# Router column groups, choice by counts, later second weights and filler products in a two-layer mixer and expert kernel

## Chip, core and metric

The kernel runs on one core of a Trainium2 chip. Its engines are named as the profile names them: PE (TensorE, matrix products), DVE (VectorE), ACT (ScalarE), POOL (GpSimd) and SP (SyncE, which issues most DMAs). The metric is the device time of one execution in microseconds (us), the median of several runs. TensorE runs at one of two clock levels, 2.4 GHz or half of it; the profile's granted clock is given as a share of the full level.

## The reference, cut to what matters

The model has two layers over 512 tokens of width 1024, all in float32. A layer has four mixers (block attention, a state space scan, an mLSTM and a latent attention) whose outputs are projected and added to the stream, and then an expert stage:

```python
def hier_moe(x, w_group, b_group, w_router, b_router, w_gate, w_up, w_down):
    t = x.reshape(bsz * s, d)
    g_prob = jax.nn.softmax((t @ w_group) + b_group, axis=-1)
    g_w, g_idx = lax.top_k(g_prob, 1)
    e_logits = ((t @ w_router) + b_router).reshape(n_tok, 4, 4)
    e_logits = jnp.take_along_axis(e_logits, idx, axis=1)[:, 0]
    e_w, e_idx = lax.top_k(jax.nn.softmax(e_logits, axis=-1), 2)
    e_w = e_w / jnp.sum(e_w, axis=-1, keepdims=True)
    ...
    hid = jax.nn.silu(t @ w_gate[e]) * (t @ w_up[e])
    return sum over the chosen e of (hid * combine[:, e]) @ w_down[e]
```

Each token picks one of 4 groups and two of the group's 4 experts. A final norm follows the second layer.

## The kernel before

The program is hand-ordered: each engine has its own list of instructions, and semaphores that count an engine's steps (`vector.at("h2")` is the count at which VectorE has done the step named h2) tie them together. A stage is a block; it ends in a barrier that every engine joins once its own instructions are through, and a second barrier clears the stage's semaphores (L204).

**Setup.** The four token tiles of the input are loaded, normed one by one (ScalarE squares and takes the root, VectorE takes the inverse and scales, L219 to L230), and tables of sines and small constants are made. TensorE has nothing here.

**Mixers.** `schedule()` is one list of operations, and each engine walks it and does its own part. TensorE first transposes the 32 pieces of the normed tokens into eight banks (`norm`, L442). ScalarE rounds each to a high part (hT_hi), VectorE takes the rest (hT_lo). Then the input projections come, unit by unit of 128 columns: small, x0, x1, B0, B1, C0, C1, mq0 and so on. A unit's weights lie in a ring that SP fills; ScalarE writes their high part (`hi`, two halves a unit, for the unit after next), POOL their low part (L1121), and TensorE does three products for each of eight row tiles (high x high, high x low, low x high). ScalarE copies a finished unit from its bank, VectorE does the four-tap convolution of the first ten units (L906, L909), ScalarE the silu. The gate rows (softplus, cumulative sums) are one chain on VectorE between the convolutions of x0 and x1; ScalarE's exponential of the last of them, `gates_c`, stands in the list behind the projection of x1, ahead of the silu of x0. A transposed projection (mv0) needs the low parts of two units. The scores of the four mixers and the output projection (`out`) follow; there VectorE adds the result to the stream, and the norm for the experts runs tile by tile.

**Experts** (`route_and_experts`). TensorE transposes the 32 pieces again (L1297); ScalarE and VectorE copy even and odd banks to h2T. The router is eight products with 20 columns of weights into one bank (w_rt), copied by ScalarE to logitsT and transposed to token rows (L1307). VectorE then chooses: the function `first_max` finds the largest of four values, the first one at a tie, in five dependent operations; it runs for the groups, then for the chosen group's experts, then for those without the best. From `chosen`, TensorE counts places by triangular products, and for the first experts VectorE compares places with a row of numbers (`match`), TensorE finds the token numbers (`find`), VectorE writes them as an index, and POOL gathers 128 token rows from DRAM (xe, three buffers). SP loads gate and up weights in two halves (w_gu, four experts deep) and down weights (w_down, three deep): those of experts 0 and 1 ahead, the others from the landing of the first gather on. For an expert TensorE turns the gathered rows (`turn`, L1333), does 24 gate and up products with split weights (ScalarE's high part L1396, VectorE's low part L1524), and the down product one expert later. At the end of an expert SP stores its rows.

**Combine.** POOL gathers each token's two result rows (eight gathers, L1709), VectorE adds them with their weights (L1718, L1721) and scales the tile before by its inverse norm (L230), ScalarE takes squares and roots. A barrier of its own stands between the stage for overflowing experts, which the inputs never enter, and this one.

## Time and profile before

| | us |
|---|---|
| median of 3 runs | 1154.15 (1151.58 to 1158.09) |
| the profiled execution | 1150.7 |
| its span, first to last instruction | 1149.0 |
| TensorE busy in the span | 978.7 (85%) |
| VectorE, ScalarE, POOL busy | 654.0, 518.8, 246.6 |
| mean granted TensorE clock | 0.945 |
| setup, up to TensorE's first transpose | 19.7 |
| layer 0's expert stage, first transpose to last down product | 350.9 to 550.4 |
| layer 1's first transpose | 578.4 |

All times of the rows further down are counted from the start of the span. A row of the order of time gives the start, the time from the first to the last instruction that it merges (x4 is four of them), engine, line, operation, output and inputs, and in brackets how long the engine was idle before and what ended that. A busy TensorE is not TensorE at its peak, as its products are pipelined: two float32 records of 512 columns overlap, so their distance counts and not their length.

### The profile page before, as it was taken

How to read it: one execution, taken by the hardware profiler on the slowest of the kernel's cores; microseconds unless marked ns; L12 is line 12 of the kernel's file. 1: busy time of each engine (PE TensorE's matmuls, PEld its weight loads, DVE VectorE, ACT ScalarE, POOL GpSimd, SP SyncE). 2: the span in 40 equal slices, each digit the busy share in tenths (PEclk: the TensorE clock that was granted, in tenths of full speed). 3: DMA queues.
4: the chain of work that ended last, by engine and by line, in shares of the span. 5: the costliest groups of instructions: out<-in, count | busy, mean ns of one | idle time of the engine just before them, and what ended most of it. 6: DMA issues, size and time to landing. Idle time of an engine off the chain costs nothing. (4 is left out here: it accounts for less than half of the span.)

```text
span 1149.0 us, 12028 instructions
## 1 busy us (share of the span) xinstructions
PE 978.7 (85%) x4264; PEld 674.6 (59%) x4265; DVE 654.0 (57%) x963; ACT 518.8 (45%) x886; POOL 246.6 (21%) x188
## 2 busy tenths in 40 slices
PE   2999999998995699999189999999979849999960
PEld 2787676564563576666067876664546526677730
DVE  5795245444424677776459833556362357777736
ACT  5536433536213356564264463445451126655522
POOL 1454223206000211010244331430320010111001
PEclk9999999999997799999689999999999869999985
DMA  5427112201207899994562731211030289999925
GB/s 184 185 89 276 40 42 81 79 1 35 94 1 295 322 347 414 414 419 169 183 226 74 239 104 42 74 44 67 1 129 1 90 327 356 408 413 409 359 75 219
DMA packets 50782, 210.42 MB, mean 183 GB/s; under 512 B 4256, under 2 KB 18848, under 8 KB 34336
## 3 DMA queue, kind: packets, MB, share of 16 engines
q1 hardware_dynamic: 43808, 184.45, 41.8%
q0 software_dynamic: 6912, 25.17, 5.9%
q8 instruction: 36, 0.59, 0.2%
q14 instruction: 26, 0.21, 0.1%
HBM read 171.85 MB, written 37.75 MB: 182 GB/s over the span
## 5 line engine op out<-in xcount | busy, mean ns | idle before, releaser
L1524 DVE TENSOR_TENSOR gu_lo<-w_gu,gu_hi 128x2048 fp32r<-128x2048 f32 x64 | 146.5, 2291 | 85.8 <-ACT gu_hi L1396 85.8
L1121 POOL TENSOR_TENSOR w_lo<-ring,w_hi 128x512 fp32r<-128x512 f32 x104 | 139.2, 1350 | 241.1 <-ACT w_hi L693 241.1
L431 PE MATMUL bank<-hT_hi,w_hi 128*128 128x512 f32 x416 | 172.0, 414 | 11.2 <-ACT conv L693 5.5
L431 PE MATMUL bank<-hT_hi,w_lo 128*128 128x512 f32 x416 | 162.8, 391 | 0.0
L431 PE MATMUL bank<-hT_lo,w_hi 128*128 128x512 f32 x416 | 162.8, 391 | 0.0
L1396 ACT ACTIVATE gu_hi<-w_gu 128x2048 fp32r<-128x2048 f32 x64 | 122.3, 1913 | 73.1 <-PE bank L1293 73.1
L1293 PE MATMUL bank<-w_down,hidT 128*128 128x512 f32 x256 | 115.4, 593 | 1.5 <-ACT hidT L1421 1.5
L1293 PE MATMUL bank<-gu_hi,xT_hi 128*128 128x512 f32 x256 | 104.7, 409 | 6.5 <-DVE xT_lo L1529 6.4
L1284 POOL DMA_INDIRECT xe<-h,idx x32 | 41.8, 1305 | 294.9 <-DVE ye L1591 212.1
L1293 PE MATMUL bank<-gu_hi,xT_lo 128*128 128x512 f32 x256 | 101.1, 395 | 0.0
L1293 PE MATMUL bank<-gu_lo,xT_hi 128*128 128x512 f32 x256 | 101.0, 394 | 0.0
L431 PEld LDWEIGHTS bank<-hT_hi,w_hi 128*128 128x128 f32 x416 | 78.5, 189 | 34.6 <-issue 9.2
L431 PEld LDWEIGHTS bank<-hT_lo,w_hi 128*128 128x128 f32 x416 | 78.6, 189 | 18.9 <-issue 3.8
L431 PEld LDWEIGHTS bank<-hT_hi,w_lo 128*128 128x128 f32 x416 | 78.5, 189 | 17.0
L693 ACT ACTIVATE w_hi<-ring 128x512 fp32r<-128x512 f32 x104 | 63.8, 627 | 26.4 <-PE bank L431 23.9
L1293 PEld LDWEIGHTS bank<-w_down,hidT 128*128 128x128 f32 x256 | 46.3, 190 | 48.0 <-issue 45.9
L431 PE MATMUL bank<-arena 128*64 128x512 f32 (+3 forms) x192 | 62.4, 465 | 7.8 <-DVE arena L1064 3.3
L909 DVE SCALAR_TENSOR_TENSOR conv<-raw,par,conv 128x512 f32<-128x512 f32 x60 | 66.6, 1111 | 2.1
L1293 PEld LDWEIGHTS bank<-gu_hi,xT_hi 128*128 128x128 f32 x256 | 48.9, 191 | 18.2 <-DVE xT_lo L1529 8.2
L693 ACT ACTIVATE arena<-bank 128x256 f32<-128x256 f32 (+2 forms) x60 | 30.2, 510 | 60.7 <-PE bank L583 50.0
L1293 PEld LDWEIGHTS bank<-gu_hi,xT_lo 128*128 128x128 f32 x256 | 48.8, 191 | 10.8
L1293 PEld LDWEIGHTS bank<-gu_lo,xT_hi 128*128 128x128 f32 x256 | 49.1, 192 | 9.3
(247 smaller groups left out, 1592.1 us busy)
## 6 DMA issues: line engine op xcount, KB each, us to landing
w_gu<-in_w_moe SPq DMA_DIRECT2D x64, 1024.0 KB, 11.1
w_down<-in_w_moe SPq DMA_DIRECT2D x32, 1024.0 KB, 7.9
ring<-in_w_in SPq DMA_DIRECT2D x24, 1024.0 KB, 4.9
y<-ye SPq DMA_DIRECT2D x32, 512.0 KB, 6.8
y<-zeros SPq DMA_DIRECT2D x2, 5120.0 KB, 20.5
residual<-arena SPq DMA_DIRECT2D x2, 2048.0 KB, 11.8
ring<-in_w_out SPq DMA_DIRECT2D x4, 1024.0 KB, 4.8
arena<-residual SPq DMA_DIRECT2D x2, 2048.0 KB, 8.0
```

The costliest lines, as they stand in the source:

```text
L431: return pe.matmul(out, lhsT, rhs, start=start, stop=stop, skip_group_check=True)
L693: act.activation(out, src, func, **kw).then_inc(scalar.done, scalar.step(name))
L909: ins = dve.scalar_tensor_tensor(cv[name], src(j), pcol("conv_w", 4 * n + j), cv[name], ALU.mult, ALU.add)
L1121: pool.tensor_tensor(w_lo[:, n % 2, HALF[part], :], ring[:, slot % 2, HALF[part], at:at + P], w_hi[:, n % 2, HALF[part], :].bitcast(F32), ...
L1284: pool.indirect_dma_start(xe[:, at, :], None, A["h2"], bass.IndirectOffsetOnAxis(ap=idx1[:, at:at + 1], axis=0)).then_inc(xe_in[at], 16)
L1293: return pe.matmul(out, lhsT, rhs, start=start, stop=stop, skip_group_check=True)
L1396: act.activation(w_hi[:, part, :], w_gu[:, e % GU_AHEAD, part, :], ACT.Copy).then_inc(scalar.done, scalar.step(f"w_hi{part}{e}"))
L1524: tt(w_lo[:, part, :], w_gu[:, e % GU_AHEAD, part, :], w_hi[:, part, :].bitcast(F32), ALU.subtract).then_inc(vector.done, vector.step(f"w_ ...
```

## The change

Six edits are made. (1) The router's weights are padded to 32 columns, and product k writes to the 32 partitions of column group k mod 4, so that four partial sums arise; a matrix `fold` adds them in the product that takes the place of the small transposes. (2) The choice is by counts: for all 16 experts at once, how many of their group are ahead (larger, or equal and earlier); those with a count below two in the best group are chosen. The chosen logits and the places are worked out behind the third index. (3) SP loads expert 1's second half and down weights only when the first gather has landed. (4) `gates_c` moves down the list. (5) In the combine stage ScalarE scales the tiles but the last, and the barrier ahead of that stage goes. (6) `keep_warm` puts products of constants on TensorE: 5 at the end of the setup, 3 behind each layer's first transposes, 4 behind the output projection, 2 behind the logits, 4 ahead of the first turn, 1 behind it, 4 in each combine stage.

```diff
@@ schedule
-    ... ("proj", "x1"), ("gates_c", None)]
+    ... ("proj", "x1")]
-          ... ("silu", "B1"), ("gate_cols", None), ("proj", "C1"),
+          ... ("silu", "B1"), ("gates_c", None), ("gate_cols", None), ("proj", "C1"),
+def keep_warm(pe, bank, const, times):
+    for _ in range(times):
+        pe.matmul(bank[:, :], const[:, 0, :], const[:, 0:4, :].rearrange("p n c -> p (n c)"), start=True, stop=True, skip_group_check=True)
@@ setup
+            @block.tensor
+            def _(pe):
+                pe.wait_ge(constants_in, 16)
+                pe.wait_ge(vector.done, vector.at("h2"))
+                keep_warm(pe, bank[0], const, 5)
+                dve.tensor_tensor(fold[:, :], C["ident"][:, 0:NR], C["ident"][:, 32:32 + NR], ALU.add)
...
@@ mixers, norm
+                    claim(2, vector, "hT2")
+                    keep_warm(pe, bank[2], const, 3)
@@ mixers, out
+                    pe.wait_ge(vector.done, vector.at("x0"))
+                    keep_warm(pe, bank[0], const, 4)
@@ moe
-        nc.all_engine_barrier()
@@ route_and_experts, SP
-                for e in range(2):
-                    load_gu(e, 0)
-                    load_gu(e, 1)
-                    load_down(e)
+                load_gu(0, 0)
+                load_gu(0, 1)
+                load_down(0)
+                load_gu(1, 0)
                 sp.wait_ge(xe_in[0], 16)
+                load_gu(1, 1)
+                load_down(1)
                 sp.wait_ge(tensor.done, tensor.at("logitsT"))
@@ route_and_experts, TensorE
-                    m = mm(bank[0][0:NR, :], w_rt[:, k, :], h2T[:, k, :], k == 0, k == KD - 1)
+                    m = mm(bank[0][32 * group:32 * group + 32, :], w_rt[:, k, :], h2T[:, k, :], k < 4, k >= 4)
-                    m = pe.transpose(bank[1][:, i * NR:(i + 1) * NR], logitsT[0:NR, i * P:(i + 1) * P], C["ident"][0:NR, 0:NR])
+                    m = mm(bank[1][:, i * NR:(i + 1) * NR], logitsT[:, i * P:(i + 1) * P], fold[:, :], True, True)
+                keep_warm(pe, bank[2], B["const"], 2)
                 pe.wait_ge(vector.done, vector.at("chosen"))
...
+                keep_warm(pe, bank[3], B["const"], 4)
                 turn(0)
+                keep_warm(pe, bank[3], B["const"], 1)
@@ route_and_experts, VectorE
-                first_max(lg[:, :, 0:NG], S_(0), oh_g[:, :, :])
...
-                first_max(el[:, :, :], S_(2), oh_e[:, 0, :, :])
...
-                first_max(el[:, :, :], S_(3), oh_e[:, 1, :, :])
...
+                tt(above[:, :, :, :], other, mine, ALU.is_gt)
+                dve.tensor_reduce(S_(0), lg_g[:, :, :], AX.X, ALU.max)
+                tt(equal[:, :, :, :], other, mine, ALU.is_equal)
+                tt(oh_g[:, :, :], lg_g[:, :, :], each(S_(0), NG), ALU.is_equal)
+                tt(equal[:, :, :, :], equal[:, :, :, :], earlier..., ALU.mult)
+                tt(oh_g[:, :, :], oh_g[:, :, :], rank, ALU.mult)
+                tt(above[:, :, :, :], above[:, :, :, :], equal[:, :, :, :], ALU.add)
+                dve.tensor_reduce(S_(1), oh_g[:, :, :], AX.X, ALU.max)
+                dve.tensor_reduce(order[:, :, :], above[:, :, :, :], AX.X, ALU.add)
+                tt(oh_g[:, :, :], oh_g[:, :, :], each(S_(1), NG), ALU.is_equal)
+                stt(per_row(either), order[:, :, :], 2.0, in_group, ALU.is_lt, ALU.mult)
...
+                match_first(0)
+                match_first(1)
                 index(0)
+                match_first(2)
                 index(1)
                 index(2)
+                ts(place[:, :, :], from_one[:, :, :], -1.0, None, ALU.add)
+                for c in range(2):
+                    tt(from_one[:, :, :], chosen[:, c, :, :], lg_x..., ALU.mult)
+                    dve.tensor_reduce(S_(2 + c), from_one[:, :, :], AX.X, ALU.add)
+                tt(S_(4), S_(3), S_(2), ALU.subtract)
@@ combine
+            @block.tensor
+            def _(pe):
+                pe.wait_ge(vector.done, vector.at("x2"))
+                keep_warm(pe, bank[0], const, 4)
-                        normalise(dve, scalar, vector, x_tm[:, i - 1, :], h_tm[:, i - 1, :], ms, i - 1)
+                        dve.reciprocal(ms[:, 2 * NT + i - 1:2 * NT + i], ms[:, NT + i - 1:NT + i])
                 for i in range(NT):
+                    if i == NT - 1:
+                        scaled(i - 1)
                     act.wait_ge(vector.done, vector.at(f"x{i}"))
                     root_mean_square(act, scalar, x_tm[:, i, :], h_tm[:, i, :], ms, eps, i)
+                    if 0 < i < NT - 1:
+                        scaled(i - 1)
```

On ScalarE, in a layer's projections, the order before was (rows is the last gate row, conv a silu in place, raw the copy of a unit, w_hi a half of a unit's high part):

```order
L693 ACT_TABLE_LOAD
L693 ACTIVATE rows<-rows 4x512
L693 ACT_TABLE_LOAD
L693 ACTIVATE conv<-conv 128x512
L693 ACTIVATE w_hi<-ring 128x512
```

and at the place where it stands in the change it is:

```order
L714 ACTIVATE conv<-conv 128x512
L714 ACT_TABLE_LOAD
L714 ACTIVATE rows<-rows 4x512
L714 ACTIVATE cols<-bank 128x512
L714 ACTIVATE w_hi<-ring 128x512
L714 ACTIVATE raw<-bank 128x512
L714 ACTIVATE w_hi<-ring 128x512
L714 ACT_TABLE_LOAD
L714 ACTIVATE conv<-conv 128x512
```

The gate row went from ahead of the silu of x0 to behind the silu of B1, and between two silus it needs a table load on either side. On TensorE, from the end of the output projection to the first expert, the order before was (const is the constants' tile, ye holds logitsT):

```order
L431 MATMUL bank<-conv,mixed 128x512 x2
L387 UNCONDITIONAL_BRANCH
L1289 UNCONDITIONAL_BRANCH
L1297 MATMUL bank<-const,arena 128x128 x32
L1293 MATMUL bank<-w_gu,w_rt 20x512 x8
L1307 MATMUL bank<-const,ye 128x20 x4
L1293 MATMUL bank<-either,order_bf 128x16 x14
L1293 MATMUL bank<-token_bf,match 128x2 x12
L1333 MATMUL bank<-const,xe 128x128 x8
```

and in the change it is:

```order
L448 MATMUL bank<-conv,mixed 128x512 x2
L239 MATMUL bank<-const 128x512 x4
L404 UNCONDITIONAL_BRANCH
L1315 UNCONDITIONAL_BRANCH
L1323 MATMUL bank<-const,arena 128x128 x32
L1319 MATMUL bank<-w_gu,w_rt 32x512 x8
L1319 MATMUL bank<-fold,ye 128x20 x4
L239 MATMUL bank<-const 128x512 x2
L1319 MATMUL bank<-either,order_bf 128x16 x14
L1319 MATMUL bank<-token_bf,match 128x2 x12
L239 MATMUL bank<-const 128x512 x4
L1360 MATMUL bank<-const,xe 128x128 x8
```

The products of constants (L239) stand ahead of the stage's barrier, behind the logits and ahead of the turn of the first gathered rows; the rest kept its order.

## Rows read from the trace of the kernel before

**Rows 1.** Page: granted TensorE clock in 40 equal slices, tenths of full speed.
```profile
PEclk9999999999997799999689999999999869999985
```

**Rows 2.** Order of time, layer 0's expert stage: start us, us, engine, line, operation.
```profile
350.86 6.17 PE L1297 MATMUL bank<-const,arena 128*128 128x128 f32 x32 [4.62 <-PEq L204]
...
356.96 7.04 PE L1293 MATMUL bank<-w_gu,w_rt 128*20 128x512 f32 x16
...
365.14 0.24 DVE L1450 TENSOR_TENSOR lg<-bank,par 128x80 f32<-128x80 f32 x1 [7.38 <-PE bank L1307]
...
371.16 0.23 DVE L1490 TENSOR_TENSOR either<-chosen 128x64 bf16<-128x64 f32 x1
...
372.59 1.29 DVE L1503 TENSOR_TENSOR match<-const,place 128x512 bf16<-128x512 f32 x2
...
374.83 1.11 POOL L1284 DMA_INDIRECT xe<-h,idx  x1 [23.90 <-DVE idx L1511]
...
375.30 4.48 DVE L1524 TENSOR_TENSOR gu_lo<-w_gu,gu_hi 128x2048 fp32r<-128x2048 f32 x2
...
379.38 1.97 PE L1333 MATMUL bank<-const,xe 128*128 128x128 f32 x8 [4.36 <-DMA xe<-h,idx]
...
383.36 0.79 PE L1293 MATMUL bank<-gu_hi,xT_hi 128*128 128x512 f32 x1 [2.01 <-DVE xT_lo L1529]
```

**Rows 3.** Stretches: us, PE, PEld, DVE, ACT, POOL busy, PEclk, DMA share, GB/s.
```profile
400.00:410.00 10.00, 10.00 (x47) 6.95 (x46) 6.96 (x9) 5.98 (x7) 1.26 (x1) 1.00 0.69 266
440.00:450.00 10.00, 10.00 (x47) 6.97 (x46) 7.21 (x9) 6.06 (x7) 1.26 (x1) 1.00 1.00 412
```

**Rows 4.** Order of time on PE, layer 0: ssd_b(0), then the next pair of scores.
```profile
113.49 2.37 PE L431 MATMUL bank<-tri,xdt 128*64 128x512 f32 x16 [0.50 <-DVE tri L982]
115.80 2.43 PE L431 MATMUL bank<-conv 128*128 128x512 f32 x8
```

**Rows 5.** Order of time on PE: down product of layer 0's expert 14.
```profile
542.17 3.59 PE L1293 MATMUL bank<-w_down,hidT 128*128 128x512 f32 x8
```

**Rows 6.** Stretches: two of layer 0's expert stage, one of layer 1's first transposes.
```profile
350.86:357.03 6.17, 6.17 (x33) 6.00 (x34) 2.08 (x3) 2.19 (x4) 0.07 (x1) 0.59 0.86 316
383.36:390.51 7.15, 7.15 (x25) 5.71 (x25) 1.14 (x2) 2.54 (x2) 0.00 (x0) 0.77 0.99 383
581.00:583.00 2.00, 2.00 (x19) 2.00 (x18) 2.00 (x4) 1.61 (x3) 0.00 (x0) 0.94 1.16 341
```

**Rows 7.** Order of time: end of the setup, layer 0's first transposes and projection.
```profile
14.82 0.75 DVE L230 TENSOR_SCALAR arena<-arena,ms 128x1024 f32<-128x1024 f32 x1
...
18.45 0.49 DVE L288 TENSOR_SCALAR sin_t<-sin_t,ccols 128x512 f32<-128x512 f32 x1 [0.74 <-ACT sin_t L298]
...
19.71 6.20 PE L442 MATMUL bank<-const,arena 128*128 128x128 f32 x32 [19.71 <-PEq L204]
...
26.75 0.47 PE L431 MATMUL bank<-hT_hi,w_hi 128*128 128x512 f32 x1 [0.84 <-issue]
```

**Rows 8.** Order of time, layer 1's projections.
```profile
610.85 0.63 ACT L693 ACTIVATE rows<-rows 4x512 f32<-4x512 f32 x1 [6.53 <-DVE rows L941]
...
615.48 0.77 PE L431 MATMUL bank<-hT_hi,w_hi 128*128 128x512 f32 x1 [2.73 <-ACT conv L693]
...
649.16 0.63 ACT L693 ACTIVATE conv<-conv 128x512 f32<-128x512 f32 x1 [2.10 <-DVE conv L909]
...
650.39 1.28 POOL L1121 TENSOR_TENSOR w_lo<-ring,w_hi 128x512 fp32r<-128x512 f32 x1 [1.81 <-ACT w_hi L693]
...
653.44 0.49 PE L431 MATMUL bank<-rows_r,pick 64*128 64x512 f32 x1
```

**Rows 9.** Order of time, end of layer 0's combine.
```profile
575.13 1.06 ACT L219 ACTIVATE arena<-arena 128x1024 f32<-128x1024 f32 x1 [1.90 <-DVE arena L1721]
...
576.84 0.75 DVE L230 TENSOR_SCALAR arena<-arena,ms 128x1024 f32<-128x1024 f32 x1
```

**Rows 10.** Page, groups: ScalarE's splits of the gate and up weights, busy, idle before.
```profile
L1396 ACT ACTIVATE gu_hi<-w_gu 128x2048 fp32r<-128x2048 f32 x64 | 122.3, 1913 | 73.1 <-PE bank L1293 73.1
```

More of the change, by code:

```diff
@@ new lines, in _ @@
+                tt(equal[:, :, :, :], equal[:, :, :, :], earlier.rearrange("p (o e) f -> p o e f", o=1).to_broadcast([P, NT * NG, EG, EG]), ALU.mult)\
+                    .then_inc(vector.done, vector.step("equal_earlier"))
+                dve.wait_ge(vector.done, vector.at("group_best"))
+                tt(oh_g[:, :, :], oh_g[:, :, :], rank, ALU.mult).then_inc(vector.done, vector.step("group_rank"))
+                dve.wait_ge(vector.done, vector.at("equal_earlier"))
+                tt(above[:, :, :, :], above[:, :, :, :], equal[:, :, :, :], ALU.add).then_inc(vector.done, vector.step("ahead"))
@@ new lines, in _ @@
+                dve.wait_ge(vector.done, vector.at("group_rank"))
+                dve.tensor_reduce(S_(1), oh_g[:, :, :], AX.X, ALU.max).then_inc(vector.done, vector.step("group_first"))
+                dve.wait_ge(vector.done, vector.at("ahead"))
+                dve.tensor_reduce(order[:, :, :], above[:, :, :, :], AX.X, ALU.add).then_inc(vector.done, vector.step("order"))
+                dve.wait_ge(vector.done, vector.at("group_first"))
+                tt(oh_g[:, :, :], oh_g[:, :, :], each(S_(1), NG), ALU.is_equal).then_inc(vector.done, vector.step("group"))
```

132 lines of the change are left out of this document (72 added, 60 removed).

## The prediction

> **What bounds the kernel now.** I read the tenths of the span first. The clock row [rows 1] is at full speed except in a few slices, most of them where a layer passes from the mixers to the experts and where it ends. There chains of small work are the bound, so I read the order of time there next.
>
> In layer 0, TensorE (PE) begins the 32 transposes of the expert stage at 350.86 and gets to the first expert only at 383.36 [rows 2]. Between them stand the router's 16 records (7.04 us), VectorE's choice (365.14 to 371.39), the gather's issue at 374.83, its landing at 379.38, the turned tokens, and the first gate product. Each link starts when the one before it ends, so what is taken out of a link comes off the end, until another resource is late. Layer 1 has the same stretch. From there to the last expert PE is the bound, 10.00 of 10 us busy [rows 3].
>
> **Router in column groups.** Eight products, as 16 records, take 7.04 us one after another [rows 2]. Now product k goes to column group k mod 4. The trace shows two groups: 16 records that alternate between two 64-wide groups take 2.37 us, eight full-width records of the same lengths 2.43 [rows 4], so twice the products run in equal time. By that four groups give 7.04/4 = 1.8; with the last operand's copy behind the last transpose I take 2.1, a gain of 4.9. The ends are 1.8 and 7.04. The four folding products load twice the weights of the four small transposes before (0.4): 0.45 lost.
>
> **Choice by counts.** VectorE's 35 small operations take 6.25 us [rows 2]. Now 13 stand on the path, five of them over 256 elements. Two 512-element comparisons take 1.29 [rows 2], so one takes 0.65, and one of 64 elements 0.23, so 256 cost 0.4 and a semaphore. 5 x 0.45 and 1.25 for the other eight, which fit between, give 3.5: 2.75 gained, ends 1.7 and 3.6. One small operation ahead of the matches goes: 0.2. What left the chain (the chosen logits and place, seven operations, 1.35 us) now stands between the third index and the splitting of the first expert's weights.
>
> **Transposes.** Four filler products now follow the output projection. Such a product is two records: four take 3.59 [rows 5], while PE would wait from 346.3 to 350.86 anyway [rows 2]. They cost nothing; at half speed they would end 2.5 late. With the clock kept up the 32 transposes lose their slow part: they took 6.17 at a mean clock of 0.59 [rows 6], so 0.59 x 6.17 = 3.65 at full clock: 2.5 gained, ends 0 and 2.5.
>
> To the gather's issue that is 2.5 + 4.9 - 0.45 + 2.75 + 0.2 = **9.9 us**. The gather now starts while the first weights still arrive, though two loads were put behind it: I take 0.7 more for its landing. The turn of its tokens, 1.97 at half clock [rows 2], takes 1.0 at full: 0.9 gained. Against that, the weights' splits (4.48 [rows 2]) now end about when the tokens are turned, since VectorE got 1.35 more ahead of them, and the four fillers ahead of the turn end before the landing only at full speed (3.4); at half (6.9) they are 2.5 late. I take 0.6 for both: **9.5** at the first gate product, bounds 6.5 and 10.5. The first expert's 24 products took 7.15 at a mean clock of 0.77 [rows 6]; at full clock 0.23 x 7.15 = 1.6 goes. Sum for the stage **11.1 a layer, 22.2 for both**.
>
> **Setup's fillers lose time.** They start after the third tile's scaling, 14.82 + 0.75 = 15.57 [rows 7], with PE unused so far. Five products are 4.3 us at full and 8.6 at half speed. PE begins slow: its 32 transposes there took 6.20 [rows 7], which by the 3.65 above means 5.1 us of half clock. In layer 1 it rose 2.9 us after PE began at 578.37 (0.94 of full over 581 to 583, so half until 581.2 [rows 6]). So the five end between 15.57 + 2.9 + 3.3 x 0.86 = 21.3 and 22.4. The block ends in barriers of all engines, PE among them, and VectorE is through at 18.94 [rows 7]. All first DMAs of the mixers come 2.4 to 3.5 later: **3.0 lost**, ends 0.9 (full speed at once) and 5.2.
>
> The three fillers behind each layer's first transposes take 2.6. They have 0.84 of idle [rows 7] and what faster transposes free, but wait for the third low copy as well. I take 0.4 late a layer, **0.8**; ends 0 and 2.6 each.
>
> **gates_c later.** ScalarE waits 6.53 us for the gate rows at 610.85, so the weights of C0 are split late; PE idles 2.73 and is slow after it [rows 8]. Moved, that wait is gone, and PE would be 2.7 us ahead in layer 0 and 4.3 in layer 1 (eight records 0.2 slower each). But ScalarE also waits for VectorE's convolutions, 2.10 at 649.16 [rows 8], and the next weights, those of mv0 and mv1, are split only behind that wait. Their first low half is ready at 651.67; PE came to them at 653.9 [rows 8]. PE's lead is cut to some 2.0, and the stall returns there: **4.0 gained in both layers**, ends -0.7 and 7 (one more table load, of which I take it that the same wait hides it; if not, 1.3 a layer).
>
> **Combine.** Scaling goes to ScalarE, whose pass over 1024 elements takes 1.06; VectorE's takes 0.75 [rows 9]. VectorE gets to the last sum some 1.1 earlier, but ScalarE scales the third tile before the last tile's square: 1.06 back. I take 0.2 gained a layer. One barrier goes: the two between 18.94 and 19.71 [rows 7] cost 0.77, so 0.35 a layer. The fillers there end at 576 to 578, about with VectorE at 577.59 [rows 9]. **1.1 gained** in both.
>
> Sum: -22.2 - 4.0 - 1.1 + 3.0 + 0.8 = **-23.5 us**. The profiled execution took 1150.7 (span 1149.0), 0.3% under the median of the runs, 1154.15; on that median the forecast is **1131**.
>
> **Rivals.**
> *The weight stream is the bound (slower).* At 440 to 450 the DMA engines are at a share of 1.00, 412 GB/s [rows 3], and two loads of 1 MB are moved from the router's time to behind the first gather. If the stream sets the experts' pace, the earlier start is worth nothing and 2.1 MB at 412 GB/s come on top, 5.1 a layer: -23.5 + 2 x (11.1 + 5.1) = +9, **1163**. It decides from where ScalarE's splits wait for a load instead of PE. For it: the full share. Against: their 73.1 us of idle are all put down to PE [rows 10], and at 400 to 410 the stream ran dry (0.69 [rows 3]). 4%.
>
> *Some weights late.* The same in part: the second half of expert 1 and all of expert 2 are issued with the landing, and expert 2's first half has 1 to 2 us in hand by my count. Up to 5.1 a layer: **1141**. 12%.
>
> *Column groups one after another.* 2 x 4.9 lost: **1141**. [Rows 4] speak against it, but for two groups. 8%.
>
> *The clock falls while the transposes run.* Half of them (1.2) and the router (2.0) are slow again, 3.2 a layer: **1137**. Against it, in layer 1 the clock rose while PE did nothing but transposes [rows 6]. The Trainium skill, "TensorE: Matmul & The Clock Gate", Part 4: PE-mode transpose, says that full clock does not engage for transposes, as they don't count as busy in the same way; by that the sum would give 1137, not 1131. The trace disagrees with it. 5%.
>
> *PE's lead at C0 is kept.* If the convolutions don't hold PE at mv0, 2.7 + 4.3 instead of 4.0: **1128**. 10%.
>
> *The fillers don't lift the clock.* 2 x (2.5 + 1.6 + 0.9) not gained, setup 5.2 instead of 3.0: **1143**. 3%.
>
> **How the numbers follow.** The forecast has 58%. Its terms at their far ends (experts 12.5 a layer, gates 7, setup 0.9; or 8.5, 0 and 5.2) give 1122 to 1142. The range, **1121 to 1143**, takes in five rivals and leaves out the stream and noise. A run of this kernel tells about 0.5% (5.8 us) from no change. Only the first rival is not faster by more; some of its weight and of losses that add up goes to no change: faster 0.93, same 0.03, slower 0.04.
>
> **What would show it.** The router's records overlapping, some 2 us in all; 13 operations in 3.5 us from the logits to the choice; the first gather issued 14 us after the stage's first transpose (24.0 before), the first gate product 23 after it (32.5 before); the clock at 1.00 through the transposes. In setup, PE's five products ending past VectorE, and the transposes starting at 22 to 23. No idle of PE at C0, and a new one of about 2 us ahead of mv0. ScalarE waiting for a weight load would prove the stream; router records 0.43 apart, the column groups wrong; a first transpose at 20 or earlier, the setup term wrong.

## The result and the profile after

| | before | after |
|---|---|---|
| median, us | 1153.95 (1151.58 to 1158.09) | 1141.22 (1139.60 to 1143.36) |
| ratio to before | | 0.9887, 95% interval 0.9854 to 0.9920 |
| span of the profiled execution | 1149.0 | 1137.9 |
| mean granted clock | 0.945 | 0.965 |

The kernel became 1.1% faster, about 13 us. The forecast was 1131, 23.5 us less on the profiled execution; its span fell by 11.1. The measured time lies at the upper part of the range, and the gain is about half of the one forecast. The table shows where the other half is, by stretches that begin and end with one product on PE (starts, us; two numbers are layer 0 and layer 1). What it and the expectations below call the first mLSTM scores is PE's first product of weighted scores with the values (`bank<-tri,v_aug`).

| stretch | before | after | forecast, both | measured, both |
|---|---|---|---|---|
| start to first transposes | 19.71 | 22.81 | +3.0 | +3.1 |
| first transposes to first projection | 7.04, 6.91 | 6.95, 6.87 | +0.8 | -0.1 |
| first projection to first mLSTM scores | 114.34, 115.80 | 116.37, 116.70 | -4.0 | +2.9 |
| those scores to the expert stage's transposes | 209.77, 209.75 | 209.71, 209.72 | 0 | -0.1 |
| transposes to first gate product | 32.50, 32.27 | 23.58, 23.17 | -19.0 | -18.0 |
| first gate product to last down product | 163.37, 163.41 | 163.10, 163.08 | -3.2 | -0.6 |
| last down product to the next layer or the end | 31.64, 42.49 | 32.42, 43.42 | -1.1 | +1.7 |
| sum | | | -23.5 | -11.1 |

In the fourth stretch the change only adds the four products of constants behind the output projection, which cost nothing. It took from 209.7 to 213.7 us in the runs below, the longest two at the lowest mean clock of that stretch, 0.976. So single spans can differ by a few us for a reason outside the change, and the experiments are read by stretches.

The page's clock row of the change, to be held against [rows 1]. Where the expert stages begin (slices 13 and 14, 32 and 33) it went from 7, 7 and 8, 6 to 9, 8 and 9, 9; the 6 of slice 20, the first combine stage, where PE has little to do, stayed.

```profile
PEclk9999999999999899999699999999999999999986
```

The order of time in layer 0's expert stage after the change, with the columns of [rows 2]:

```profile
355.84 3.69 PE L1323 MATMUL bank<-const,arena 128*128 128x128 f32 x32 [1.18 <-PEq L205]
...
359.46 1.92 PE L1319 MATMUL bank<-w_gu,w_rt 128*32 128x512 f32 x16
...
363.20 0.23 DVE L1483 TENSOR_TENSOR lg_x<-bank,par 128x64 f32<-128x64 f32 x1 [2.87 <-PE bank L1319]
...
365.52 0.23 DVE L1511 SCALAR_TENSOR_TENSOR either<-order,oh_g 128x64 bf16<-128x64 f32 x1
...
366.40 1.91 ACT L1425 ACTIVATE gu_hi<-w_gu 128x2048 fp32r<-128x2048 f32 x1 [4.36 <-DMA w_gu<-in_w_moe]
...
368.92 1.11 POOL L1310 DMA_INDIRECT xe<-h,idx  x1 [13.01 <-DVE idx L1542]
...
368.97 6.50 PE L239 MATMUL bank<-const 128*128 128x512 f32 x8
...
370.72 4.49 DVE L1563 TENSOR_TENSOR gu_lo<-w_gu,gu_hi 128x2048 fp32r<-128x2048 f32 x2
...
376.32 1.09 PE L1360 MATMUL bank<-const,xe 128*128 128x128 f32 x8 [0.85 <-DMA xe<-h,idx]
...
379.42 0.50 PE L1319 MATMUL bank<-gu_hi,xT_hi 128*128 128x512 f32 x1 [1.15 <-DVE xT_lo L1568]
```

The 32 transposes took 3.69 us, where [rows 2] have 6.17; the router's 16 records 1.92, where they have 7.04; VectorE's choice 2.55 (363.20 to 365.75), where it was 6.25. The gather is issued 13.08 us after the first transpose, 10.9 earlier than before. But it lands (PE's turn at 376.32 waited for it) 7.40 behind its issue, and before the change 4.55. ScalarE's first split now waits 4.36 for its load. Stretches of the same stage (us, PE, PEld, DVE, ACT, POOL busy, granted clock, DMA share, GB/s):

```profile
355.84:359.53 3.69, 3.69 (x36) 3.52 (x40) 2.08 (x3) 2.20 (x4) 0.07 (x1) 1.00 0.76 289
369.00:373.00 4.00, 4.00 (x9) 1.80 (x7) 3.68 (x11) 3.40 (x4) 3.39 (x3) 0.50 1.02 427
387.00:388.30 1.30, 0.44 (x2) 0.20 (x2) 1.28 (x3) 1.30 (x2) 0.00 (x0) 1.00 0.98 416
388.30:391.40 3.10, 3.06 (x7) 2.51 (x8) 2.37 (x3) 0.97 (x2) 0.00 (x0) 0.50 1.01 425
```

The clock is at 1.00 while only transposes run. From 369 to 373, behind the gather's issue, the DMA engines are at a full share: it comes into a stream of weights that is still running. Before the change the share was 0.13 over the 4 us around its issue:

```profile
372.83:376.83 4.00, 0.76 (x12) 0.56 (x12) 3.57 (x9) 0.00 (x0) 1.69 (x2) 0.50 0.13 36
```

The packets of the DMA queues (q0 carries POOL's gathers, q1 SP's loads; packets, MB, busy share) show how the landing is made up. The first row covers the 4 us behind the issue in the change (368.92 to 372.90), the second the 3.4 us from there to PE's turn:

```profile
q1 hardware_dynamic: 223, 1.70, 100.7%
```

```profile
q0 software_dynamic: 340, 1.27, 93.5%
```

For 4 us only weights moved and no packet of the gather; where the stream had ended before or soon after the issue (before the change, e4, e5, e7, e12) its first packet came 1.7 to 1.8 us behind it. Then the gathers of the first three experts, issued 1.2 to 1.4 us apart, moved side by side: of the 1.27 MB moved by PE's turn the first one's 128 rows are 0.52. Each landed 7.2 to 7.4 behind its own issue.

The last two rows of the stretches are what took back the first expert's gain: PE is busy for 0.44 of 1.30 us, and then the clock is at 0.50 for 3 us, over expert 1's products. The order of time on PE shows the two idle pieces there, 0.99 and 0.76 (before the change they were 0.97 and 0.76, and the clock stayed at 1.00):

```profile
387.14 0.44 PE L1394 MATMUL bank<-const,hid 128*128 128x128 f32 x2 [0.99 <-DVE hid L1624]
388.34 0.80 PE L1319 MATMUL bank<-gu_hi,xT_hi 128*128 128x512 f32 x1 [0.76 <-DVE xT_lo L1568]
```

The setup after the change, in order of time. The products of constants hold PE until 22.01, VectorE is through at 18.54, and the first projection comes 3.01 later than in [rows 7]:

```profile
15.32 6.69 PE L239 MATMUL bank<-const 128*128 128x512 f32 x10 [15.32 <-DVE arena L231]
...
18.05 0.49 DVE L305 TENSOR_SCALAR sin_t<-sin_t,ccols 128x512 f32<-128x512 f32 x1 [0.23 <-ACT sin_t L315]
...
22.81 3.69 PE L459 MATMUL bank<-const,arena 128*128 128x128 f32 x32 [0.80 <-PEq L205]
...
27.48 2.84 PE L239 MATMUL bank<-const 128*128 128x512 f32 x6 [0.99 <-DVE hT_lo L916]
...
29.76 0.79 PE L448 MATMUL bank<-hT_hi,w_hi 128*128 128x512 f32 x1
```

In the mixers the wait of 2.73 us at C0 [rows 8] is gone in both layers, and this one came, in order of time of layer 0:

```profile
94.81 0.63 ACT L714 ACTIVATE conv<-conv 128x512 f32<-128x512 f32 x1 [2.63 <-DVE conv L930]
...
96.04 2.95 POOL L1142 TENSOR_TENSOR w_lo<-ring,w_hi 128x512 fp32r<-128x512 f32 x2 [1.81 <-ACT w_hi L714]
...
97.45 0.36 PE L448 MATMUL bank<-w_hi,hT_hi 128*128 128x256 f32 x1 [2.40 <-POOL w_lo L1142]
```

ScalarE waits for VectorE's convolution, POOL for ScalarE's split, PE for POOL's low part, 2.40 us. The same place in stretches (columns as above), with the clock falling behind the wait (in layer 1 it did not fall here, but some 20 us later):

```profile
95.10:97.40 2.30, 0.00 (x0) 0.00 (x0) 2.23 (x3) 1.86 (x4) 1.36 (x2) 1.00 1.08 386
97.40:99.40 2.00, 1.95 (x12) 1.98 (x13) 1.97 (x2) 0.00 (x0) 1.59 (x1) 0.70 1.09 387
```

And the end of layer 0's combine, in order of time. The third tile's scaling on ScalarE (570.67) waited for its inverse, which stands on VectorE behind the last sum, and the last tile's square comes only after it, 1.17 behind that sum, where in [rows 9] it follows at once:

```profile
569.27 1.28 DVE L1765 SCALAR_TENSOR_TENSOR arena<-w_gu,sm,arena 128x1024 f32<-128x1024 f32 x1
...
570.67 1.15 ACT L1776 ACTIVATE arena<-arena,ms 128x1024 f32<-128x1024 f32 x1 [1.18 <-DVE ms L1768]
...
571.72 1.04 ACT L220 ACTIVATE arena<-arena 128x1024 f32<-128x1024 f32 x1
...
573.41 0.75 DVE L231 TENSOR_SCALAR arena<-arena,ms 128x1024 f32<-128x1024 f32 x1
```

### The profile page after: what moved, and what is told of

Its sections match the earlier page's. It is cut to its first block and busy times, and to the rows that moved or that the text cites. A ratio compares the mean times of both kernels' runs of the same rounds, so it can differ in the third digit from the quotient of the medians.

```text
span 1137.9 us, 12172 instructions
## 1 busy us (share of the span) xinstructions
PE 1006.3 (88%) x4354; PEld 683.5 (60%) x4355; DVE 647.3 (57%) x934; ACT 527.8 (46%) x894; POOL 249.4 (22%) x188
## 5 line engine op out<-in xcount | busy, mean ns | idle before, releaser
L448 PE MATMUL bank<-hT_hi,w_lo 128*128 128x512 f32 x416 | 163.2, 392 | 0.0
L239 PE MATMUL bank<-const 128*128 128x512 f32 x82 | 48.9, 745 | 58.8 <-DVE arena L1765 41.6
L239 PEld LDWEIGHTS bank<-const 128*128 128x128 f32 x82 | 18.9, 243 | 81.4 <-DVE arena L1765 43.2
```

Of the source, the lines that this page charges most:

```text
L239: pe.matmul(bank[:, :], const[:, 0, :], const[:, 0:4, :].rearrange("p n c -> p (n c)"), start=True, stop=True, skip_group_check=True)
L448: return pe.matmul(out, lhsT, rhs, start=start, stop=stop, skip_group_check=True)
```

## Experiments

All are edits of the changed kernel. Each ratio is to the kernel before. A landing is counted from the issue of the first gather to PE's turn of its tokens, which waited for it unless the text says otherwise.

**e1_gates_back** puts `gates_c` where it was:

```diff
-    ... ("proj", "x1")]
+    ... ("proj", "x1"), ("gates_c", None)]
-    ... ("silu", "B1"), ("gates_c", None), ("gate_cols", None),
+    ... ("silu", "B1"), ("gate_cols", None),
```

> The changed kernel with gates_c put back behind the projection of x1. Theory (VectorE sets the pace): between the first projection and the first mLSTM scores VectorE's chain of convolutions is the bound, so the PE time won at C0 only became a wait ahead of mv0, with a clock at half behind it, and the move costs 2.0 us in layer 0 and 0.9 in layer 1. Then PE waits 2.7 at C0 again, the 2.4 ahead of mv0 are gone, and the time falls by 2.9 us. Rival (the move is a gain, as forecast, and something else ate it, such as the later start of the weights behind the setup): the time rises by about 4 us, and the stretch from the first projection to the scores gets longer than 128.7 us.

Ratio 0.9863 (0.9837 to 0.9890). The stretch from the first projection to the first mLSTM scores took 115.84 and 116.17 us, 0.5 less in either layer. The wait of 2.74 at C0 was back, the one ahead of mv0 gone. Neither theory got the size: the move gains nothing. In both layers the clock fell behind the wait at C0, as in layer 1 before the change; in layer 0 before the change the same wait of 2.74 left it at 1.00, and that stretch of 114.34 was the short one. So with the clock's fall on both sides layer 0 loses 0.5 us by the move, and not 2.0. The change's 116.70 in layer 1 is a long one too: in e3, e4, e6, e7 and e8, which have the change's mixers, it took 115.64 to 115.69 there, at a mean clock of 1.00. Held against 114.34, at the same clock, that is a loss of 1.3 us by the move. Where the clock fell, the stretch took 116.1 to 116.7 with the move and 115.8 to 116.2 without.

**e9_two_taps** makes VectorE's chain shorter:

```diff
-                    for j in (1, 2, 3):
+                    for j in (1, 3):
```

> The changed kernel with the third of the four taps left out of VectorE's ten convolutions a layer; this part of the computation is missing, all else stays. Theory (VectorE sets the pace from the first projection to the first mLSTM scores): the stretch, 116.4 us in the first layer of the change, loses what PE waits and runs slowly in it, 4 to 5 us (waits of 0.28, 2.40, 0.49 and 1.21, some 1.5 for the half clock), down to 111 to 113, and no wait of over 1 us is left ahead of mv0. Rival (the low parts of the weights, or PE's own products, are the bound): the stretch stays within 1 us of 116.

Ratio 0.9795 (0.9756 to 0.9834), with that part of the work left out. The stretch took 111.23 and 111.57 us, 5.1 less in either layer; against the 115.64 to 115.69 of layer 1 in the five runs named above, with the clock up in both, it is 4.1. Order of time on PE: mv0 follows the products ahead of it with no wait.

```profile
94.77 0.49 PE L448 MATMUL bank<-rows_r,pick 64*128 64x512 f32 x1
95.19 0.38 PE L448 MATMUL bank<-w_hi,hT_hi 128*128 128x256 f32 x1
```

With `gates_c` late and VectorE unloaded, PE's waits go. So VectorE's chain sets the pace of this stretch, as the theory said (it is busy for 57.3 of the 60.5 us from its first to its last convolution, though for little of the time behind it), and time won by PE at C0 can only become a wait further down.

**e10_warm_c0** is e1 with two products of constants ahead of C0:

```diff
                     claim(b, scalar, name)
+                    if name == "C0":
+                        keep_warm(pe, bank[b], const, 2)
```

> The changed kernel with gates_c back behind the projection of x1 and two products of constants in the 2.7 us that PE then waits ahead of C0. Theory (what that wait costs is the half clock behind it): the clock stays at 1.00 over the 10 us that follow, and the stretch from the first projection to the first mLSTM scores takes 114.3 to 114.8 us in both layers, as in layer 0 before the change, where the clock did not fall, in place of 115.8 and 116.2 with gates_c put back alone. Rival (VectorE's chain ends the stretch whatever the clock): 115.7 or more, as now.

Ratio 0.9859 (0.9827 to 0.9891). Stretches of layer 0 at C0, of e1 and then of e10 (columns as above), and e10's products of constants in order of time:

```profile
61.30:63.30 2.00, 1.97 (x6) 1.57 (x7) 1.93 (x3) 1.52 (x4) 2.00 (x2) 0.63 0.00 0
```

```profile
61.00:63.00 2.00, 2.00 (x10) 1.48 (x9) 1.97 (x2) 0.97 (x2) 2.00 (x2) 1.00 0.00 0
```

```profile
59.46 1.98 PE L239 MATMUL bank<-const 128*128 128x512 f32 x4 [1.72 <-ACT raw L716]
```

The clock stayed at 1.00 in both layers, and the stretch took 115.38 and 115.43, 0.5 and 0.7 less than e1. That lies between the two expectations: the half clock cost some of it, and a wait of 1.3 for POOL's low part, further down, took up the rest. The 114.34 of layer 0 before the change was not reached. Of the last 1.0, 0.7 is the products' own: they start only when ScalarE has freed their bank, 1.72 us into the wait, and C0 begins at 60.88, 30.92 behind the first projection, where it was 30.21. The other 0.3 is open.

**e2_two_in_setup**:

```diff
-                keep_warm(pe, bank[0], const, 5)
+                keep_warm(pe, bank[0], const, 2)
```

> The changed kernel with two products of constants at the end of the setup in place of five. Theory (PE only holds the barrier): two products at half clock end at 15.3 + 3.4 = 18.7 us, ahead of VectorE, so the block ends 3.1 earlier and the first projection starts at 26.8 in place of 29.8, since that one waits for the low part of the first weights and not for the transposes; the time falls by 3.0 us. Rival (the five products buy the fast transposes): with two the 32 transposes take 6.2 us again, the three products behind them push the first projection to 28.5, and only 1.2 us are won.

Ratio 0.9847 (0.9817 to 0.9878). The first transpose came at 19.92, in place of 22.81, and the first projection at 27.38, in place of 29.76: 2.4 of the 3.0 expected, and 1.1 ahead of the rival's 28.5. In the other runs with five products the first projection came at 29.54 to 31.18, so the gain is 2.2 to 3.8. The weights' low part was ready at 26.69, where the theory has the projection; the last 0.7 is the rival's, as the transposes took 5.4 us and the three products behind them held PE. Five products still cost more at the barrier than they buy.

**e3_loads_ahead** undoes the later loads:

```diff
                 load_gu(1, 0)
+                load_gu(1, 1)
+                load_down(1)
                 sp.wait_ge(xe_in[0], 16)
-                load_gu(1, 1)
-                load_down(1)
```

> The changed kernel with expert 1's second half and its down weights loaded ahead of the first gather again, as before the change. Theory (the bytes queued ahead set the landing): 2.1 MB more at 412 GB/s land the first gather up to 5.1 us later, 12.5 us behind its issue in place of 7.4, and since the experts' pitch stays at 10.15 us nothing gives it back: 4 to 5 us a layer, 8 to 10 in all. Rival (the gather's own rows set the landing, and moving the loads bought nothing): landing 7.4 behind its issue as now, time within 1 us.

Ratio 0.9893 (0.9863 to 0.9923). Order of time, the gather's issue and PE's turn behind its landing:

```profile
369.73 1.11 POOL L1310 DMA_INDIRECT xe<-h,idx  x1 [13.01 <-DVE idx L1542]
...
379.15 1.09 PE L1360 MATMUL bank<-const,xe 128*128 128x128 f32 x8 [4.01 <-DMA xe<-h,idx]
```

The landing took 9.4 us in layer 0 and 8.4 in layer 1, where the change has 7.4 and 7.1; PE's turn came 2.0 and 1.35 later, not 5. So the loads queued ahead do slow the gather, and the later loads gained 1.4 to 2.0 a layer at the turn. But 2.1 MB are 5.1 us of stream, and it was not that much: the gather does not stand in line behind all that is queued. As in the change, only weights moved in the first 4 us behind the issue (1.68 MB). In the 5.4 us from there to the turn (373.73 to 379.15) the loads' queue took two thirds of the 2.28 MB that moved:

```profile
q1 hardware_dynamic: 219, 1.54, 68.4%
```

The other third went to the gathers, so the first landed 9.4 behind its issue, the second 11.7 and the third 14.3. By the last down product 1.25 and 0.1 us of the loss were left, as the clock did not fall at expert 1 in this run.

**e4_router_one_group** puts the router back into one group, with the small transposes:

```diff
-                    m = mm(bank[0][32 * group:32 * group + 32, :], w_rt[:, k, :], h2T[:, k, :], k < 4, k >= 4)
+                    m = mm(bank[0][0:NR, :], w_rt[:, k, 0:NR], h2T[:, k, :], k == 0, k == KD - 1)
```

> The changed kernel with the router's eight products in one column group and the four small transposes behind them, as before the change. Theory (the landing is set by the bytes): the router takes 7.0 us in place of 2.0, less 0.65 for the fold, so the first gather is issued 4.4 later, 17.5 us after the stage's first transpose; it lands 4.55 behind its issue, as before the change, 22.0 in place of 20.5 after the first transpose: 1.5 us a layer, 3 in all. Rival (every link of the chain counts): 4.4 us a layer, 9 in all.

Ratio 0.9921 (0.9891 to 0.9952). Order of time, router, gather, turn:

```profile
360.55 7.04 PE L1319 MATMUL bank<-w_gu,w_rt 128*20 128x512 f32 x16
...
374.44 1.11 POOL L1310 DMA_INDIRECT xe<-h,idx  x1 [17.44 <-DVE idx L1542]
...
380.62 1.04 PE L1360 MATMUL bank<-const,xe 128*128 128x128 f32 x8
```

The router took 7.04 again and the gather was issued 4.43 later. It landed 5.0 and 4.5 us behind its issue, close to the theory's 4.55, so 2.1 and 1.9 later than in the change; the rest of the 4.43 is its faster landing when fewer weights are still on their way. But PE's turn came 3.2 and 2.7 later, as it did not wait for the landing here: the row at 380.62 has no idle before it, and PE was still at the four products of constants (6.3 us for eight records), 1.2 and 0.8 us past the landing. So the theory had the landing right, and missed that these products hold the turn; 60 to 70% of what the column groups take out of the chain arrives.

**e7_loads_behind**:

```diff
-                load_down(0)
-                load_gu(1, 0)
                 sp.wait_ge(xe_in[0], 16)
+                load_gu(1, 0)
                 load_gu(1, 1)
+                load_down(0)
                 load_down(1)
-                keep_warm(pe, bank[3], B["const"], 4)
+                keep_warm(pe, bank[3], B["const"], 2)
```

> The changed kernel with expert 1's first half and expert 0's down weights moved behind the first gather's landing too, and two products of constants ahead of the first turn in place of four. Theory (the bytes queued ahead set the landing): 2.1 MB fewer, so the stream is through about 5 us earlier and the gather lands 4.5 to 6.2 us behind its issue in place of 7.4: 1.2 to 2.9 us a layer, 2.5 to 6 in all, as expert 1's halves still land ahead of ScalarE's splits (3 to 5 us in hand). Rival (the later weights are then late): ScalarE waits for a load at expert 1, the second expert's gate comes later, and the time is the same or longer.

Ratio 0.9862 (0.9827 to 0.9897). The landing took 5.4 and 4.4 us, and PE's turn came 2.0 and 2.7 earlier: the theory. But in layer 1 ScalarE waited for expert 1's first half, on its order of time:

```profile
938.58 1.91 ACT L1425 ACTIVATE gu_hi<-w_gu 128x2048 fp32r<-128x2048 f32 x1 [6.44 <-DMA w_gu<-in_w_moe]
```

There the stretch from the first gate product to the last down product grew from 163.1 to 166.2, which is the rival; in layer 0 PE's clock was at half for the turn, which cost 0.9 of the 2.0. From the first transpose to the last down product the sum is 1.1 less in layer 0 and 0.5 more in layer 1.

**e5_no_fillers** leaves out every call of `keep_warm`, all seven of this form:

```diff
-                keep_warm(pe, bank[0], const, 5)
```

> The changed kernel without any product of constants. Theory (the landing hides most of what they speed up): the setup gives back 3.1 us. In each expert stage the transposes take 6.1 in place of 3.7, so the first gather is issued at 15.5 in place of 13.0 us after the first transpose; it lands at 20.5 to 21.5, as the bytes queued ahead of it last until 20.5 anyway. The turn costs 0.9 more, the first expert's products 1.5 more, and the 1.25 us that the second expert now loses at half clock may come back: 1 to 3.5 us a layer. Together between 1 us faster and 4 us slower than the change. Rival (the fillers are worth what the prediction gave them, 5.0 us a layer, against 3.0 in the setup): 7 us slower.

Ratio 0.9893 (0.9858 to 0.9927), the same as the change's. The first projection came at 26.77, the 3 us of the setup were back. From the expert stage's first transpose to the last down product it took 189.32 and 190.67 us, 2.6 and 4.4 more than the change. The gather was issued 2.5 and 2.95 later, yet PE turned its tokens 0.55 earlier in layer 0 and 1.6 later in layer 1. The stretch from the first projection to the first mLSTM scores took 115.3 in both layers, 1.1 and 1.4 less than in the change, at a mean clock of 1.00. The theory's sum held; taken together the products of constants are worth nothing that can be measured, and the gain of the change comes from its other edits.

**e8_warm_expert1** adds products where the clock fell:

```diff
+                    if e == 0:
+                        keep_warm(pe, bank[5], B["const"], 1)
                     turn_hidden(e)
+                    if e == 0:
+                        keep_warm(pe, bank[5], B["const"], 1)
```

> The changed kernel with one more product of constants on either side of expert 0's two small transposes, where PE idles 0.99 and 0.76 us just before its clock falls. Theory (those two idle pieces bring the fall): expert 1's products run at full clock, the gates of expert 0 and 1 are 8.7 us apart in place of 9.97, 1.2 us a layer, 2.5 in all. Rival (the clock falls there anyway, or the products push the small transposes back): the distance stays at 10 or grows, no gain.

Ratio 0.9866 (0.9831 to 0.9901). Order of time on PE:

```profile
391.33 1.10 PE L239 MATMUL bank<-const 128*128 128x512 f32 x2
...
392.73 1.02 PE L239 MATMUL bank<-const 128*128 128x512 f32 x2
393.65 0.50 PE L1319 MATMUL bank<-gu_hi,xT_hi 128*128 128x512 f32 x1
```

The first two are the added products; expert 1's first record has 0.50, where it had 0.80. The gates (ScalarE's silu) of experts 0 and 1 are 8.69 and 8.70 us apart, where the change has 9.97 and 9.99, and the stretch to the last down product took 161.76 and 161.83, 1.3 less: the theory. In the six expert stages of the three kernels with these products the clock did not fall there; in the sixteen of the change, e1 to e4, e6, e9 and e10 the stretch took 163.0 to 163.2 in ten. In the other six the clock stayed at 1.00 there without them (161.8 to 161.9 in five), through the same two idle pieces. So the products keep the fall away, but the pieces alone do not bring it; what else decides is open.

**e6_vector_scaling** has the scaling in VectorE's loop again:

```diff
-                        dve.wait_ge(scalar.done, scalar.at(f"rms{i - 1}"))
-                        dve.reciprocal(ms[:, 2 * NT + i - 1:2 * NT + i], ms[:, NT + i - 1:NT + i])...
+                        normalise(dve, scalar, vector, x_tm[:, i - 1, :], h_tm[:, i - 1, :], ms, i - 1)
-                    if i == NT - 1:
-                        scaled(i - 1)
...
-                    if 0 < i < NT - 1:
-                        scaled(i - 1)
```

> The changed kernel with the combine stage's scaling on VectorE again (its products of constants and the missing barrier stay). Theory (the third tile's scaling on ScalarE stands ahead of the last tile's square): the last square starts 1.1 us earlier, the last sum 0.6 later; from the first gather to the end of the last scaling 20.5 us in place of 21.1, 0.5 to 1 us a layer won. Rival (the gathers' landings set the end): no change of more than 0.2 us a layer.

Ratio 0.9877 (0.9839 to 0.9914). Order of time at the end of layer 0's combine: PE's products of constants, the last square, the last scaling.

```profile
567.76 5.61 PE L239 MATMUL bank<-const 128*128 128x512 f32 x7
...
570.12 1.06 ACT L220 ACTIVATE arena<-arena 128x1024 f32<-128x1024 f32 x1 [1.92 <-DVE arena L1765]
...
571.83 0.75 DVE L231 TENSOR_SCALAR arena<-arena,ms 128x1024 f32<-128x1024 f32 x1
```

From the first gather to the end of the last scaling it took 20.63 and 20.34, where the change has 21.22 and 21.09: 0.6 and 0.75 won. The size is the one expected, but the other runs with the change's combine took 19.9 to 21.7 here, by the landings ahead of the last sum. What is fixed is the part behind that sum: 2.5 us in both layers here and before the change, 3.6 in every stage of the change's form. But the stretch to the next layer took 32.60 (32.42 with the change), as PE's products of constants, at half clock here, end at 573.37, behind VectorE's 572.58, and the barrier waited for them. Over the other runs with the change's combine this stretch took 30.65 to 32.93, so what the scaling alone is worth is within the spread.

**e11_best** and **e12_best_down0** put together what worked: two products in the setup, e10's and e8's edits; e12 also loads expert 0's down weights behind the landing and has three products ahead of the first turn.

```diff
-                load_down(0)
                 load_gu(1, 0)
                 sp.wait_ge(xe_in[0], 16)
                 load_gu(1, 1)
+                load_down(0)
                 load_down(1)
-                keep_warm(pe, bank[3], B["const"], 4)
+                keep_warm(pe, bank[3], B["const"], 3)
```

> The edits that the runs so far speak for, together: two products in the setup in place of five, gates_c back with two products ahead of C0, one product on either side of expert 0's small transposes. Theory (each is worth what its stretch showed): 2.9 us from the setup, 1.3 a layer from the second expert, 1 to 2 a layer from C0: 7.5 to 9.5 us below the change, some 1133 on the median. Rival (they hide behind one another): less than 4 us.

> The same with expert 0's down weights moved behind the first gather's landing and three products ahead of the first turn in place of four. Theory (the bytes queued ahead set the landing): 1 MB fewer, the gather lands 1 to 2.5 us earlier, and expert 1's first half, which stays ahead, is in time: 1 to 2 us a layer below the run before. Rival (later weights are late at expert 1, or PE's clock falls ahead of the turn with fewer products): the same time or more.

e11: 0.9826 (0.9799 to 0.9853), 1136.1 us beside 1156.05 for the kernel before on the same chip. By stretches it is 1.9 below the change to the first projection, 1.0 and 1.3 in the mixers, 1.3 a layer in the experts: 6.8, a little under what was expected. e12: **0.9781** (0.9751 to 0.9812), 1130.66 us. Order of time, issue and turn:

```profile
366.17 1.11 POOL L1312 DMA_INDIRECT xe<-h,idx  x1 [13.00 <-DVE idx L1548]
...
371.76 1.09 PE L1362 MATMUL bank<-const,xe 128*128 128x128 f32 x8 [1.32 <-DMA xe<-h,idx]
```

The landing took 5.6 us. PE's turn came 2.0 earlier in either layer than in e11. ScalarE waited 2.2 and 2.7 us for a load of weights at expert 1, but off the path: expert 1's gate came 8.7 behind expert 0's, as in e8. Its interval and the change's do not overlap; those of e11 and e12 do, so the gain of the last step is read from the stretches: 1.9 a layer up to the last down product.

## Why the prediction was half right

**The chain to the gather: right.** The transposes took 3.69 against 3.65 forecast, the router 1.92 against 2.1, the choice 2.55 against 3.5 (its 256-element operations took 0.29 to 0.43 and the small ones fit between). In all 10.9 us to the gather's issue, 9.9 forecast. With the 0.6 for splits and fillers that was not needed (the turn took 3.11 to the first gate product, in place of 3.98), 18.0 of the 19.0 up to that product came in both layers, in spite of the landing.

**The landing: mis-sized.** The step that failed is "I take 0.7 more for its landing". It was 2.85 more in layer 0 and 2.6 in layer 1, as the stream still ran for 4 us behind the issue and the next two gathers then shared the engines with the first. The prediction had the stream at a full share as a rival, but asked whether it would bind the experts, where the pitch stayed PE's (10.15 us); it bound the gather. Runs e3, e7 and e12 move the landing with the bytes queued ahead, and e4 and e5 show that links taken out of a chain that ends in a transfer arrive only in part. That ScalarE waits for a load was named as proof of the stream; it waited 4.36 us for the first expert's first half, off the path, since VectorE's splits still ended 1.1 and 0.7 ahead of the turn.

**The first expert: right, and given back.** From its first product to ScalarE's silu it took 6.33 us in place of 7.83, 1.5 against 1.6 forecast. The 1.25 lost at expert 1 was in no term: before the change the clock stayed at 1.00 there, through idle pieces of the same length. e8 shows that the fall of the clock is the loss, and that two products cure it; where it did not fall by itself, the whole 1.6 a layer arrived (161.8 against 163.4).

**The setup: right.** 3.1 against 3.0, by the mechanism given, and e2 gives 2.4 of it back. The products behind the first transposes cost 0.2 in layer 0, where the weights' low part was ready at 29.59 and the projection came at 29.76; 0.4 was forecast.

**gates_c: wrong.** The failing step is "PE's lead is cut to some 2.0, and the stall returns there: 4.0 gained in both layers". The wait that was to return was found, at its place and for its reason, but PE's lead there was not 2 us. The products of mv0 began 67.7 us behind the first projection in both layers; before the change they began at 67.0 and 68.6, so 0.7 was lost and 0.9 won, and falls of the clock further on took more. VectorE's chain is the bound through the convolutions (e9), and it got longer: from the first convolution to the end of the last, 60.5 us in place of 59.6, with the same 57.3 of work. The idle in it is 3.2 us in every stage with `gates_c` late and all taps, and 2.2 in every one with it early (before the change, e1, e10, e11, e12). The trace shows where this 1.0 us a layer comes from: the moved gate row and its table load stand on ScalarE ahead of two copies that VectorE waits for. Before the change neither copy was waited for there. In order of time, after the change:

```profile
71.14 1.28 ACT L714 ACT_TABLE_LOAD   x1
...
73.78 0.17 DVE L967 TENSOR_SCALAR neg_a<-cols 128x16 f32<-128x16 f32 x1 [0.40 <-ACT cols L714]
...
74.93 1.07 DVE L927 TENSOR_SCALAR conv<-raw,par 128x512 f32<-128x512 f32 x1 [0.97 <-ACT raw L714]
```

So the second step that failed is "one more table load, of which I take it that the same wait hides it". That the load alone, without the row, would cost this much no run shows.

POOL's low parts are also not free for VectorE. Order of time after the change, three taps with POOL idle and three with POOL at its low parts from 62.11 on:

```profile
58.52 2.33 DVE L930 SCALAR_TENSOR_TENSOR conv<-raw,par,conv 128x512 f32<-128x512 f32 x3
...
61.46 4.18 DVE L930 SCALAR_TENSOR_TENSOR conv<-raw,par,conv 128x512 f32<-128x512 f32 x3
```

2.33 us and 4.18 us for the same work. The Trainium skill, "SBUF — State Buffer", section "SBUF: two separate sides", says that VectorE's operations with two SBUF inputs and those of GpSimd that read SBUF take one pair of ports in turn, each for a whole instruction; these rows agree. But it is not what the move cost: before the change other taps paid for it, and the thirty of a layer took 33.7 and 33.0 us then and 32.7 after.

**The combine: wrong in sign, small.** It said 1.1 gained and 1.7 were lost. Of the terms, the last square pushed back by 1.06 was right (1.17). The missing barrier gave more than its 0.35: from the barrier behind the experts to the first gather it took 1.41 and 1.51 us, before 2.08 and 2.09. In layer 0 this was lost again, as SP's wait for the experts' stores ended 0.95 later: from the last down product to the first gather it took 10.42 and 9.58, before 10.13 and 10.16. What the term left out is that, behind the last sum, ScalarE's scaling and square now stand in line: 3.6 us to the end of the last scaling in place of 2.5 (e6), against 0.6 and 0.1 that the last sum came earlier. Another 0.5 of the loss lies behind layer 1's last scaling, and no run shows why.

**Rivals.** Column groups one after another: excluded by 1.92. The clock falling while transposes run: excluded, as it was at 1.00 over 3.69 us of nothing else. The Trainium skill, "TensorE: Matmul & The Clock Gate", Part 4: PE-mode transpose, says that full clock does not engage for them. The trace differs, and the measurement decides. Some weights late gave the time that came, 1141, but not for its reason: no expert of the change waited for a load on the path. That PE's lead is kept was the wrong way round.

**The range: luck in part.** Three of the seven stretches missed by 2.6 to 6.9 us, all to the slow side. That 1141 lies in the range is owed to its width, which the rivals and the far ends set, and not to these terms.

## What to carry to other kernels

Before time won on one engine is counted, look who is busy without a break over the whole stretch; here VectorE was, up to its last convolution, and PE's gain of 2.7 us became a wait of 2.4. What moves on another engine must not come ahead of what the busy one waits for (1.0 us a layer behind `gates_c`). A chain that ends in a transfer is worth shortening only as far as the queue ahead of that transfer lets it land: move out of its way what is needed last (expert 0's down weights, 1.9 us a layer), not what is needed next (e7). Products that only keep the clock up pay where PE would wait anyway and work follows at once (1.3 us at expert 1), and cost time where a barrier or rows that have landed wait for them (3 us in the setup, 1.2 and 0.8 in e4).

## What was not expected of the hardware

The same wait does not always cost the clock: 2.74 us at C0 left it at 1.00 in layer 0 before the change and brought it to half in layer 1, and in both layers of e1. The stretch around it was 1.5 to 1.8 us longer where the clock fell; e10, which keeps it up at the cost of 0.7, took 0.5 and 0.7 of that back. Four column groups of 32 ran the router's 16 records of 512 columns in 1.92 us, 3.7 times as fast as one group (7.04). The first gather of 128 rows took from 4.4 to 9.4 us to land, by what else was queued on the DMA engines: its first packet moved 1.7 to 1.8 us behind the issue when the stream of weights had ended or was about to, and 4.0 to 4.3 when more was still to come.
